# Last pooled products and memory slices moved behind the last outputs, gate operands split a stage earlier, prefetches on GpSimd's queue

**Profile.** The page is one execution under the profiler, slowest core; times in us unless marked ns, Lnnn a source line. Parts: engine busy times, 40 slices in busy tenths (PEclk is TensorE's granted clock), DMA queues, the critical chain, the costliest instruction groups (busy, mean ns, idle before and its releaser), DMA issues. The chain is left out here.

```text
span 2827.5 us, 36176 instructions
## 1 busy us (share of the span) xinstructions
PE 2658.8 (94%) x14103; PEld 2331.7 (82%) x14103; DVE 1429.4 (51%) x2275; ACT 986.3 (35%) x1816; POOL 91.3 (3%) x197
## 2 busy tenths in 40 slices
PE   7998896999899899799799999999989999999998
PEld 7887564888789877588699999999978888888887
DVE  5873472432411455366576666667744444544444
ACT  4331222332322344343365555656632112221211
POOL 0003000000000000000000000000000000000001
PEclk9999998999999999899999999999999999999999
DMA  5444985344443544478954574384373333633222
GB/s 164 126 137 134 263 214 159 135 175 168 143 155 94 183 133 144 162 289 289 324 174 140 166 235 136 120 268 145 117 249 90 105 90 105 208 93 96 79 82 67
DMA packets 374773, 449.49 MB, mean 159 GB/s; under 512 B 83789, under 2 KB 315533, under 8 KB 372236
## 3 DMA queue, kind: packets, MB, share of 16 engines
q1 hardware_dynamic: 349852, 424.85, 47.1%
q0 software_dynamic: 4736, 13.11, 1.5%
q10 hardware_dynamic: 20016, 9.21, 1.1%
HBM read 295.16 MB, written 151.94 MB: 158 GB/s over the span
## 5 line engine op out<-in xcount | busy, mean ns | idle before, releaser
L2906 DVE TENSOR_TENSOR s_xs<-s_xs,s_ps_acc 128x1024 f32<-128x1024 f32 x136 | 165.9, 1221 | 390.1 <-PE s_ps_acc L83 390.1
L81 PE MATMUL banks<-s_ops,s_w 128*128 128x384 f32 (+1 forms) x960 | 314.0, 327 | 11.7 <-DVE s_part L2620 8.0
L82 PE MATMUL banks<-s_ops,s_w 128*128 128x384 f32 (+1 forms) x960 | 313.3, 326 | 0.0
L83 PE MATMUL banks<-s_ops,s_w 128*128 128x384 f32 (+1 forms) x960 | 313.2, 326 | 0.0
L81 PE MATMUL s_ps_acc<-s_w,s_a_halves 128*128 128x512 f32 x728 | 283.8, 390 | 0.0
L83 PE MATMUL s_ps_acc<-s_w,s_a_halves 128*128 128x512 f32 x728 | 283.7, 390 | 0.0
L82 PE MATMUL s_ps_acc<-s_w,s_a_halves 128*128 128x512 f32 x728 | 283.7, 390 | 0.0
L81 PEld LDWEIGHTS banks<-s_ops,s_w 128*128 128x128 f32 x960 | 180.7, 188 | 13.5 <-issue 11.5
L82 PEld LDWEIGHTS banks<-s_ops,s_w 128*128 128x128 f32 x960 | 180.8, 188 | 0.0
L83 PEld LDWEIGHTS banks<-s_ops,s_w 128*128 128x128 f32 x960 | 180.7, 188 | 0.0
L82 PEld LDWEIGHTS s_ps_acc<-s_w,s_a_halves 128*128 128x128 f32 x728 | 137.0, 188 | 28.6
(11 more groups left out here) (406 smaller groups left out, 5973.0 us busy)
## 6 DMA issues: line engine op xcount, KB each, us to landing
ahead_up_raw<-in_w_up_dram SPq DMA_DIRECT2D x96, 512.0 KB, 5.0
ahead_down_raw<-in_w_down_dram SPq DMA_DIRECT2D x64, 512.0 KB, 3.7
scr_h<-s_hs SPq DMA_DIRECT2D x16, 1792.0 KB, 7.2
scr_a<-s_c SPq DMA_DIRECT2D x32, 768.0 KB, 4.3
s_a<-scr_a SPq DMA_DIRECT2D x48, 512.0 KB, 5.0
s_x<-in_x_prompt_dram SPq DMA_DIRECT2D x32, 512.0 KB, 4.8
s_ops<-scr_h SPq DMA_DIRECT2D x20, 768.0 KB, 10.4
scr_a<-s_c SPq DMA_DIRECT2D x16, 640.0 KB, 3.2
```

Source lines behind the costliest of these rows:

```text
L81: nc.tensor.matmul(out, w_hi, x_hi, start=first, stop=False, skip_group_check=onto)
L82: nc.tensor.matmul(out, w_hi, x_lo, start=False, stop=False, skip_group_check=onto)
L83: return nc.tensor.matmul(out, w_lo, x_hi, start=False, stop=last, skip_group_check=onto)
L2906: nc.vector.tensor_tensor(xs[:, slot], xs[:, slot], acc[:, u.bank(e)].rearrange("p a n -> p (a n)"), ALU.add).then_inc(sum_ok, 1)
```

**Starting point.**

- time, median of 3 (lowest to highest): 2825.08 us (2824.36 to 2825.71)
- the profiled execution: its time, its span: 2829.32 us, 2827.5 us
- TensorE busy: 2658.8 us (94%)
- VectorE busy: 1429.4 us (51%)
- ScalarE busy: 986.3 us (35%)
- mean granted TensorE clock: 0.973
- DMA, mean: 159 GB/s

**Reference program.**

```python
h = rmsnorm(x, g_mix)
z = h @ w_in
y_pool, new_hist = pool_mixer(z[..., :D_POOL], pool_hist, pos0, w_pool, pool_scale)   # windows 2, 4, 8, 16, then a product each
y_ssm, hr, hi = s5_mixer(z[..., D_POOL:], ...)                                        # complex diagonal scan
#   y = gelu(y);  y = y * sigmoid(y @ w_glu + b_glu)                                  # the gates
x = x + concatenate([y_pool, y_ssm]) @ w_out
x = x + cross_attn(rmsnorm(x, g_xattn), mk, mv, w_q, w_o)   # mk, mv: memory (256 tokens) @ w_k, w_v
x = x + square(relu(rmsnorm(x, g_mlp) @ w_up)) @ w_down
y = rmsnorm(x, g_final)
```

**Change tried.** In the mixers' stage, four of the sixteen memory slices that stood between outputs 8 and 31, and the eight pooled products of the last channel group, now come behind the last output. The second half of the last store of `scr_y` is issued by GpSimd instead of ScalarE. `w_glu` is loaded and split in this stage, and the first four blocks of `v` are loaded in it, once `scr_y` has landed. The waits for the last stores of the pooled results and of the memory values move to the loads of the next stage that need them. In `attention`, the load of `w_o` goes from SyncE's queue to GpSimd's, at most two slices under way at a time; in `attended_projection` the load of `up_ops` goes to GpSimd's queue and is issued two tiles earlier.

```diff
 def mixers_memory_and_pools(...):
+        SLICE_AT = (9, 11, 13, 15, 17, 18, 19, 21, 23, 25, 27, 29)
         def slice_with_output(g):
-            return 8 + g // 2 if g < 8 and g % 2 else 16 + (g - 8) // 3 * 2 + (g - 8) % 3 if g >= 8 and (g - 8) % 3 < 2 else None
+            return 8 + g // 2 if g < 8 and g % 2 else 16 + SLICE_AT.index(g) if g in SLICE_AT else None
         def pooled_with_output(g):
-            return (0, g - 4) if 4 <= g < 8 else (g // 4, g % 4) if g >= 8 else None
+            return (0, g - 4) if 4 <= g < 8 else (g // 4, g % 4) if 8 <= g < 24 else None
...
             # sync
+                sp.wait_ge(inj_mm, PAIRS)
+                sp.dma_start(glu_raw, io["w_glu"][0].rearrange("(k p) n -> p k n", p=P)).then_inc(between.glu_in, 16)
                 store_outputs(2)
                 store_outputs(3)
+                sp.wait_ge(late_st, STEP // 2 * 16)
+                sp.wait_ge(stored, 7 * STEP // 2 * 16)
+                sp.wait_ge(pooled_ok, 8)
+                for i in range(4):
+                    sp.dma_start(between.v[:, i], scr["y"][:, :, 2 * i:2 * i + 2].rearrange("m p j c -> p m (j c)")).then_inc(between.gate_in[i], 16)
                 sp.wait_ge(last_ok, 4)
...
-                sp.wait_ge(kv_st, 16 * sum(PASS_STORES))
                 sp.wait_ge(kT_st, 4 * 16)
-                sp.wait_ge(pool_st, 9 * 16)
-                sp.wait_ge(late_st, STEP // 2 * 16)
-                sp.wait_ge(stored, (4 + 7 * STEP // 2 + 2) * 16)
+                sp.wait_ge(ends_st, 6 * 16)
...
             # gpsimd
+                for j in range(STEP // 2, STEP):
+                    pool.wait_ge(out_ok, GROUPS)
+                    pool.dma_start(scr["y"]...[3][:, :, j], u[...]).then_inc(late_st, 16)
...
             # scalar, behind the outputs
+                for i in range(4):
+                    scaled(6, i)
                 for part in range(2):
                     act.wait_ge(last_tr, 1)
...
+                act.wait_ge(between.glu_in, 16)
+                act.wait_ge(pooled_ok, 8)
+                nc.scalar.activation(between.glu[:, 0], glu_raw, ACT.Copy).then_inc(between.glu_hi, 1)
+                for i in range(4):
+                    scaled(7, i)
...
+                memory_pass(3)
             # vector, behind windows(7)
+                dve.wait_ge(between.glu_hi, 1)
+                nc.vector.tensor_tensor(between.glu[:, 1], glu_raw, between.glu[:, 0].bitcast(F32), ALU.subtract).then_inc(between.glu_lo, 1)
             # tensor, behind the last output
+                pool_product(6, 0)
+                memory_slices(28, 29)
+                pool_product(6, 1)
+                memory_slices(29, 30)
+                pool_product(6, 2)
...
+                pool_product(6, 3)
+                memory_slices(30, 32)
+                pool_product(7, 0)
...
+                for i in range(1, 4):
+                    pool_product(7, i)

 def gate_and_output_projection(...):
-                sp.dma_start(glu_raw, io["w_glu"][0].rearrange("(k p) n -> p k n", p=P)).then_inc(glu_in, 16)
-                load_block(0)
-                load_block(1)
...
-                load_block(2)
-                load_block(3)
+                sp.wait_ge(between.kv_st, 6 * 16)
...
-                act.wait_ge(glu_in, 16)
-                nc.scalar.activation(glu_hi, glu_raw, ACT.Copy).then_inc(gluhi_ok, 1)
...
-                dve.wait_ge(gluhi_ok, 1)
-                for k in range(4):
-                    nc.vector.tensor_tensor(glu_lo[:, k], glu_raw[:, k], glu_hi[:, k].bitcast(F32), ALU.subtract).then_inc(glulo_ok, 1)

 def attention(...):
-                        for k in range(4):
-                            sp.dma_start(ahead.w_o[:, k], w[k]).then_inc(ahead.w_o_in[k], 16)
...
-                        for k in range(4, KD):
-                            sp.dma_start(ahead.w_o[:, k], w[k]).then_inc(ahead.w_o_in[k], 16)
...
             # gpsimd
+                pool.wait_ge(turned, keys_turn_of[STREAMS - 1, 1] + 2)
+                for k in range(KD):
+                    if k == 4:
+                        pool.wait_ge(sc_mm, place[STEP - 1] + 1)
+                    if k >= 2:
+                        pool.wait_ge(ahead.w_o_in[k - 2], 16)
+                    pool.dma_start(ahead.w_o[:, k], w[k]).then_inc(ahead.w_o_in[k], 16)

 def attended_projection(...):
-                    if 12 <= t < 14:
-                        load_up_operands(t % 2)
...
             # gpsimd
                 for t in range(TILES):
                     pool.wait_ge(var, t + 1)
                     nc.gpsimd.tensor_tensor(stat[:, t % 2, 2:3], stat[:, t % 2, 1:2], expo[:], ALU.pow).then_inc(rstd, 1)
+                    if t in (10, 12):
+                        load_up_operands(t // 2 - 5)
```

More of the change, by code:

```diff
@@ L710, in _, with __init__, hold_scale, hold_values @@
                                     tap_products(q // 2)
-def mixers_memory_and_pools(nc, outer, io, scr, phase, memT, steps):
+class Between:
+    COLUMNS = 12288
+    MORE = 4 * 4 * 2 * NC
+    def __init__(self, nc, lasting, base):
+        sem = lambda n: lasting.new("be_" + n)
+        at = lambda name, column, shape, dt: nc.alloc_sbuf_tensor_at("between_" + name, [P, *shape], dt, offset=base + 4 * column)
+        self.weights = at("weights", 0, [KD, D], F32)
+        self.glu, self.v = at("glu", 8192, [2, 4, DP], F32R), at("v", 12288 + KD, [4, 4, 2 * NC], F32)
+        self.glu_in, self.glu_hi, self.glu_lo, self.gate_in = sem("glu_in"), sem("glu_hi"), sem("glu_lo"), [sem(f"gate_in{i}") for i in range(4)]
+        self.kv_st, self.pool_st = sem("kv_st"), sem("pool_st")
+        self.h = at("h", 8192, [4, KD, P], F32)
+        self.rawkv = at("rawkv", 0, [2, 2, D], F32)
+        self.q_first = at("q_first", 0, [2, KD, P], F32)
+        k, q = at("k", 4096, [2, KD, MEM], F32R), at("q", 8192, [2, 2, KD, P], F32R)
+        self.k_hi, self.k_lo = (k[:, l] for l in range(2))
+        self.q_hi, self.q_lo = (q[:, l] for l in range(2))
+        self.g_in, self.w_q_in, self.h_in = sem("g_in"), [sem(f"w_q_in{k}") for k in range(KD)], [sem(f"h_in{i}") for i in range(4)]
+        self.k_in, self.v_in, self.khi, self.klo = (sem(n) for n in ("k_in", "v_in", "khi", "klo"))
+        self.q_in, self.qhi, self.qlo = [sem(f"q_in{i}") for i in range(2)], sem("qhi"), sem("qlo")
+        self.sk_in = [sem(f"sk_in{i}") for i in range(2)]
+    def hold_scale(self, g_query):
+        self.g_query = g_query
+    def hold_values(self, v_halves):
+        self.v_hi, self.v_lo = (v_halves[:, l] for l in range(2))
+def mixers_memory_and_pools(nc, outer, io, scr, phase, memT, steps, between):
     sem = lambda n: outer.new("s3_" + n)
@@ L728, in mixers_memory_and_pools @@
         HW = HC + STREAMS
+        kv = sb("kv", [P, 2, 512])
+        ext = sb("ext", [P, 2, EX, HW])
+        sums = sb("sums", [P, 2, EX - 1, HW])
+        toep = sb("toep", [P, 2, QG, 2 * P])
         ident = sb("ident", [P, P])
@@ L732, in mixers_memory_and_pools @@
         outm = sb("outm", [P, 2, 2, 2, STEP + 1, SG])
-        toep = sb("toep", [P, 2, QG, 2 * P])
         ha = sb("ha", [P, 2, PAIRS, NC])
@@ L759, in mixers_memory_and_pools @@
         tail = sb("tail", [P, 4, HIST])
-        tails, tailp = hist, wring[0:HIST, 0]
+        tails, tailp = hist, sb("tailp", [HIST, DP])
+        glu_raw = injT[:].rearrange("p a b c n -> p (a b c n)").rearrange("p (k n) -> p k n", k=4)
         inj_ps = ps("inj", [P, 2, 512])
@@ L774, in mixers_memory_and_pools @@
         w_in, w_free = [sem(f"w_in{i}") for i in range(WR)], sem("w_free")
-        kv_ok, kT_tr, kT_ok, kv_st, kT_st = sem("kv"), sem("kT_tr"), sem("kT"), sem("kv_st"), sem("kT_st")
+        kv_ok, kT_tr, kT_ok, kv_st, kT_st = sem("kv"), sem("kT_tr"), sem("kT"), between.kv_st, sem("kT_st")
         ext_in = [sem(f"ext_in{i}") for i in range(2)]
         wp_in, hist_in, own_in, scale_in = (sem(n) for n in ("wp_in", "hist_in", "own_in", "scale_in"))
-        hist_tr, hist_ok, cnt_ok, pooled_ok, pool_mm, pool_ok, pool_st = (
-            sem(n) for n in ("hist_tr", "hist", "cnt", "pooled", "pool_mm", "pool", "pool_st"))
-        tail_tr, tail_ok, late_st = sem("tail_tr"), sem("tail"), sem("late_st")
+        hist_tr, hist_ok, cnt_ok, pooled_ok, pool_mm, pool_ok = (
+            sem(n) for n in ("hist_tr", "hist", "cnt", "pooled", "pool_mm", "pool"))
+        pool_st = between.pool_st
+        tail_tr, tail_ok, late_st, ends_st = sem("tail_tr"), sem("tail"), sem("late_st"), sem("ends_st")
+        SLICE_AT = (9, 11, 13, 15, 17, 18, 19, 21, 23, 25, 27, 29)
         LEFT = lambda s: HC if s % 2 == 0 else HW
@@ L882, in _ @@
                 load_outm(7)
+                sp.wait_ge(inj_mm, PAIRS)
+                sp.dma_start(glu_raw, io["w_glu"][0].rearrange("(k p) n -> p k n", p=P)).then_inc(between.glu_in, 16)
                 store_outputs(2)
                 store_outputs(3)
+                sp.wait_ge(late_st, STEP // 2 * 16)
[3 more added lines that the diff above has]
```

(91 more changed lines are left out.)

7 lines of the change are left out of this document (removed).

**Effect.** The edit hardly moved the run time (-0.47%).

The kernel after takes 2811.66 us (median of 4 runs, 2810.29 to 2816.54), the kernel before 2825.39 us on the same chip: a ratio of 0.9953, with a 95% interval of 0.9940 to 0.9967. That is 13.7 us or 0.5% faster, in the forecast range; the likeliest case had been 26 us.

A forecast was written before the change was run, and what follows sets the result against it. TensorE was busy for 94% of the span, so the change was to pay where it stands still: 2825 - 19 (hole and clock) - 5 (w_o) - 2 (operand prefetch) = 2799 us, range 2786 to 2813 us.

The forecast's parts named there:

- the likeliest case: Whole kernel: 2799 us predicted, against 2825 us before; chance 0.92 for faster by over 0.2%.
- The hole before the first gate: Between the mixers' last product and the first gate: TensorE's 27.74 us hole shrinks by 8 + 9 = 17 us.
- The gates' operands prepared early: Start of the gates' stage: w_glu split, blocks loaded, so the first gate needs some 3 us, not about 12.
- The stage's end: End of the mixers' stage: about 8 us sooner, near 473 us, with the last product near 465 to 467 us.
- Little of it should be lost again: Behind the first gate: w_out's loads also start earlier, so little of the 17 us gain should be lost.
- The shorter stretch at the low clock: Around the hole before the first gate: a shorter stretch at the low clock adds 2 us of gain.
- w_o on GpSimd's queue: Attention's end: w_o's loads no longer stand before the attended outputs' stores in one queue, giving back about 5 us.
- The MLP's operands on GpSimd's queue: Attended projection: the operand prefetch may remove a 3.4 us wait; counted as 2 us.
- The way to the other side: GpSimd's slow issue of y's last stores and the operands holds back gates and norms: 2833 us; slower, chance 0.03.
- Its other half: Gates' stage: w_out's loads, not the gates, set the first projection; part of the 2833 us loss case.

**Why the prediction had the direction right and the gain about twice too large.**

**The main cause of the outcome.** The change saves 13.7 us, from two places of about equal worth. With the queue moves alone the kernel took 2818.73 us, 7.1 us more than with the whole change: that is the share of the mixers' and gates' stages. With the whole change but w_o's load back on SyncE's queue it took 2817.64 us, 6.0 us more: that is w_o's share. From the intervals of the ratios I estimate that each share is known to some 5 us either way, but the traces bear both out: the first output projection comes 6.3 to 7.5 us sooner with the mixers' part, and attention is shorter with w_o moved in all six kernels that have it so. Moving the MLP's operands brought nothing: with that load back it took 2809.28 us, against 2811.66 us.

**The hole before the first gate, foretold at 17 us less, plus 2 us for the clock.** This step failed in its size. Measured, the mixers' part is worth 7 us: 9.1 us from the operands prepared early and 2.0 us from the stage's end, less 3.8 us given back before the first output projection. The terms one by one:

- *The gates' operands prepared early* were foretold at 9 us. They gave that: the first gate started 2.6 us behind the start of its stage, against 11.7 us before (481.5 to 493.2 us).
- *The stage's end*, foretold 8 us sooner with the last product near 465 to 467 us, came 2.0 us sooner (203.0 to 201.0 us), counted as all positions here from the first injection, the stage's first product of the state-space part. The outputs ended 8.3 us sooner, where 12 us had been foretold (four slices of 1.88 us and eight products of 0.7 us would even make 13 us of moved work). I had counted the moved products as 0.7 us of work each. The last four run as a chain in one PSUM bank, the later ones 1.56 us apart, since each waits for ScalarE's two copies, and the second waits longer, behind the 1.91 us copy of w_glu. The last of them ended at 472.1 us of the trace, 6.8 us later than the last product before. Only then does ScalarE copy the pooling state's tails, whose small store is the last: it landed at 479.5 us, 4.1 us behind its issue (2.3 us before), and the next stage started 1.2 us behind that. Putting the tails ahead of these products made the store land 3.6 us sooner, but the stage ended no sooner, as ScalarE's last copies and stores then ended 3.1 us later and set the end themselves.
- *"Little of it should be lost again"* was the wrong step. From the first gate to the first output projection the kernel takes 29.9 us, 26.1 us before, so 3.8 us were given back. Before, the first four slices of w_out were issued 9 to 6 us ahead of the first gate, under the hole. Their load did start sooner, as foretold, but the gates moved forward more: now the first is issued 2 us ahead of the first gate, so ScalarE waits for it and TensorE stood 2.67 us for the first gate's sigmoid. In this stretch TensorE waited 5.4 us for sigmoids, 3.1 us before, and was busy 24.6 us, 23.0 us before, with the same matmuls at a lower mean clock. Forming the gates first only moved the stall (6.52 us later on, stretch 30.0 us). That the load and the eight splits of w_out set this stretch is argued; the run showed only that the order does not.
- *The shorter stretch at the low clock* didn't come. The hole of 11 us left TensorE at 1.2 GHz like the one of 28 us. Windows of the gates' first microseconds, before and after (columns: stretch, busy us of PE, PEld, DVE, ACT, POOL, granted clock, DMA share, GB/s):

```profile
493.10:497.00 3.90, 3.83 (x17) 3.86 (x18) 3.90 (x4) 3.32 (x4) 0.00 (x0) 0.50 1.04 394
```

```profile
483.20:487.00 3.80, 3.70 (x16) 3.73 (x17) 2.02 (x2) 1.80 (x2) 0.00 (x0) 0.50 0.98 401
487.00:491.00 4.00, 2.07 (x10) 1.75 (x8) 3.89 (x4) 3.53 (x4) 0.00 (x0) 0.70 1.03 415
491.00:495.00 4.00, 3.26 (x18) 3.26 (x19) 1.41 (x4) 1.54 (x4) 0.00 (x0) 0.72 1.03 405
```

In the kernel after the clock was still mixed (0.70, 0.72) when TensorE stood for the sigmoid; from 483 to 513 us its mean was 0.78, against 0.82 from 493 to 519 us before.

**w_o on GpSimd's queue, foretold at 5 us.** Right in place, and in size as far as can be told: 6.0 us by the medians, and attention is 8 us shorter in this pair of traces (210.8 to 202.8 us). TensorE's wait for ScalarE's copy fell from 8.5 to 3.5 us, and was 8.7 us with the load put back.

**The MLP's operands on GpSimd's queue, foretold at 2 us.** Wrong. The wait of 3.4 us that I took it from stands in that one trace: with the load as before it stayed away, and the kernel was no slower.

**The way to the other side**, that GpSimd's slow issue would hold back gates and norms, did not happen: its eight stores of y took 4.23 us to issue under TensorE's moved work, and the gates' first operands lay ready when their stage began. Its other half, that w_out's loads and not the gates set the first projection, fits the 3.8 us given back, though no run shows it alone.

**What to carry to other kernels.**

Work that is moved behind the last result has to be priced as it will run there, not as it ran between other work: a chain through one PSUM bank costs its round trip (1.56 us here), not its matmul (0.7 us), and nothing hides it at the end. Before the end of a stage is forecast, find what ends it: here it was the landing of one small store, behind the copies behind the chain, and once that store was out of the way, another row of work set an end that was 1.6 us later than the old one. A load that is put earlier runs beside the transfers that are there: beside the one of w_glu a store took 11.3 us instead of 6.2 us, which cost nothing only where no buffer waited for it. When a hole is cut short, look at what ran under it; the next stage's weights were loading there, and part of the gain went to them. A wait of a few microseconds that one trace shows once is no basis for a term of a sum.

**What the runs showed of the hardware.**

The same program varied more than I had expected: 29 executions of the kernel before took 2817.28 to 2829.90 us, a range of 0.45%, beside three runs within 0.05% at first. The profiled executions differ little up to the first output projection (240.2 and 240.8 us in the two kernels with the old mixers' stage, 233.3 to 233.9 us in four with the new one that differ only behind or at the gates), and more in attention (199.3 to 206.2 us with w_o on GpSimd's queue). A difference of 5 us in a single pair of traces says little here about attention and much about the mixers.

The next stage's first instruction came 1.1 to 1.3 us behind the landing of the last store that SyncE waited for, in seven traces, and 1.4 us behind ScalarE's last issue in the one where that came last.

A store of 512 KB took 6.2 us from issue to landing in the kernel before, and 11.3 and 11.6 us in two kernels where a load of 1 MB had been issued 0.8 us ahead of it in another queue.
